# GLA's opening on one Trainium2 core: two weight copies on another engine, two more projection pieces before the decayed keys

## What was changed

In ml, chunks 0 and 1 stay with GpSimd alone; for chunks 2 and 3 ScalarE now makes wH, chunk 2 between the two exponentials of g_E and chunk 3 after the exponential of g_v, and GpSimd only wL. From chunk 4 on nothing differs. TensorE issues 15 pieces instead of 13 before it waits for the decayed keys, and one instead of two behind their transposes, so that 16 pieces, not 15, stand ahead of the recurrence's first scores. The rest of the program order is as it was, so every later place holds the piece that is one further on, and one piece less is left for the end.

```diff
-        def both_loop(pool, name, count=12, per=4):
+        def both_chunk(pool, n, i=0, per=0):
...                                       (the body of both_loop's inner turn, unchanged)
+        def both_loop(pool, name, count=12, per=4, first=0):
             base = CHUNK[name]
-            with pool.Fori(0, count // per) as i:
+            with pool.Fori(first, count // per) as i:
                 for j in range(per):
...
+                    both_chunk(pool, base + j, i, per)
@@ layer_pool
-                for name in ("ml", "df", "merge0"):
+                for j in range(2):
+                    both_chunk(pool, CHUNK["ml"] + j)
+                for j in range(2, 4):
+                    low_chunk(pool, CHUNK["ml"] + j)
+                both_loop(pool, "ml", first=1)
+                for name in ("df", "merge0"):
                     both_loop(pool, name)
@@ gla_act
                 for m in range(2):
                     act.wait_ge(s.g_b_ready, past(s.g_b_ready) + m + 1)
                     act.activation(g_E[:, m, :], g_b[:, m, :], ACT.Exp, scale=1.0 / 16).then_inc(s.g_e, 1)
+                    if m == 0:
+                        act.wait_ge(s.wl_split, CHUNK["ml"] + 2)
+                        high_chunk(act, CHUNK["ml"] + 2)
                 act.wait_ge(s.g_v_ready, past(s.g_v_ready) + 1)
                 act.wait_ge(s.g_e, past(s.g_e) + 2)
                 act.activation(g_b[:, :, :], g_b[:, :, :], ACT.Exp, scale=-1.0 / 16).then_inc(s.g_e, 1)
                 act.activation(g_v[:, :, :], g_v[:, :, :], ACT.Exp, scale=1.0 / 16).then_inc(s.g_e, 1)
+                high_chunk(act, CHUNK["ml"] + 3)
@@ gla_pe
-                fill(13)
+                fill(15)
                 pe.wait_ge(s.g_kd, past(s.g_kd) + 1)
                 to_tokens_pe(pe, TOK["kd"], [A[:, 2 + m, :] for m in range(2)])
-                fill(2)
+                fill(1)
                 pe.wait_ge(s.tok_copied, past(s.tok_copied) + TOK["kd"] + 5)
```

More of the change, by code:

```diff
@@ L557, in low_chunk @@
             turned.then_inc(s.wl_split, 1)
-        def both_loop(pool, name, count=12, per=4):
+        def both_chunk(pool, n, i=0, per=0):
+            pool.wait_ge(s.w_in[n % RAW], w_count(n, i, per))
+            pool.wait_ge(s.chunk_done, n + per * i - (SPLIT - 1))
+            for k in (0, KD // 2):
+                half = slice(k, k + KD // 2)
+                turned = pool.tensor_tensor(wH[n % SPLIT][:, half, :], raw[n % RAW][:, half, :],
+                                            ones[:, 0:1].unsqueeze(1).to_broadcast([P, KD // 2, P]), ALU.mult)
+            turned.then_inc(s.wh_split, 1)
+            pool.wait_ge(s.wh_split, n + 1 + per * i)
+            for k in (0, KD // 2):
+                half = slice(k, k + KD // 2)
+                turned = pool.tensor_tensor(wL[n % SPLIT][:, half, :], raw[n % RAW][:, half, :],
+                                            wH[n % SPLIT][:, half, :].bitcast(F32), ALU.subtract)
+            turned.then_inc(s.wl_split, 1)
+        def both_loop(pool, name, count=12, per=4, first=0):
             base = CHUNK[name]
-            with pool.Fori(0, count // per) as i:
+            with pool.Fori(first, count // per) as i:
                 for j in range(per):
[L564 to L578, removed]
+                    both_chunk(pool, base + j, i, per)
         def w_count(slot_chunk, i, per):
```

## The program it belongs to

```python
xn = _rmsnorm(h, g_mix)
proj = jnp.einsum('bld,de->ble', xn, w_in)      # gq gk gv gr glr | mq mk mv mo mif | dq dk dv
log_a = jax.nn.log_sigmoid(jnp.einsum('blr,re->ble', glr, w_gla_gk) + b_gla_gk) / GLA_GATE_NORM

def step(S, inp):                                # GLA, one chunk of 64 tokens
    qi, ki, vi, gi = inp
    b = jnp.cumsum(gi, axis=-2)
    qg = qi * jnp.exp(b)
    kg = ki * jnp.exp(-b)
    A = jnp.where(mask, jnp.einsum('bhtd,bhsd->bhts', qg, kg), 0.0)
    o = jnp.einsum('bhtd,bhdv->bhtv', qg, S) + jnp.einsum('bhts,bhsv->bhtv', A, vi)
    b_last = b[..., -1:, :]
    kd = ki * jnp.exp(b_last - b)                # GLA's decayed keys
    S = jnp.exp(b_last)[..., 0, :, None] * S + jnp.einsum('bhsd,bhsv->bhdv', kd, vi)
    return S, o
```

## The kernel as it stood

| | |
|---|---|
| time of the kernel before, median of 3 runs | 2327.76 us (2323.2 to 2330.46) |
| the profiled execution: its own time, its span | 2324.61 us, 2322.8 us |
| granted TensorE clock, mean | 0.993 |
| busy: TensorE matmuls | 2247.9 us, 97% |
| busy: GpSimd | 1135.9 us, 49% |
| busy: VectorE | 995.6 us, 43% |
| busy: ScalarE | 666.3 us, 29% |
| share of the chain that ended last: TensorE L630 (the pieces) | 75% |
| the same: GpSimd L576 and L570 (wL, wH of ml, df, merge) | 1% each |

### Profiler output for the unedited kernel

How to read it: one execution, slowest core, us unless ns; L and a number is a source line. 1 busy time by engine, 2 the same in 40 slices (tenths; PEclk the granted TensorE clock), 3 DMA queues, 4 the chain that set the end, 5 groups by cost and what they waited for, 6 DMA issues and landing times.

```text
span 2322.8 us, 43264 instructions
## 1 busy us (share of the span) xinstructions
PE 2247.9 (97%) x17964; PEld 2158.1 (93%) x17964; DVE 995.6 (43%) x1254; ACT 666.3 (29%) x1004; POOL 1135.9 (49%) x765
## 2 busy tenths in 40 slices
PE   7999999998999999999999999999999999999998
PEld 7989898987999999999998989888889999999997
DVE  3262744642454434312625357265234534442234
ACT  3222214342133222222423031233311422222234
POOL 4464545554744434444546545455456434434444
PEclk9999999999999999999999999999999999999999
DMA  5522316235242332233344241331443332222231
GB/s 140 143 56 71 79 46 131 74 91 148 83 130 84 89 90 82 75 88 100 83 118 101 55 103 46 66 124 43 142 123 114 98 91 84 87 86 76 86 97 57
DMA packets 371675, 213.76 MB, mean 92 GB/s; under 512 B 34338, under 2 KB 356998, under 8 KB 370770
## 3 DMA queue, kind: packets, MB, share of 16 engines
q1 hardware_dynamic: 369714, 205.11, 32.2%
q10 hardware_dynamic: 1824, 6.69, 0.8%
HBM read 195.88 MB, written 15.88 MB: 91 GB/s over the span
## 4 chain that ended last, share of the span: by engine, by line
PE 87%; DVE 5%; POOL 2%; ACT 2%; issue 2%; DMA 1%; SPq 0%; DVEq 0%; POOLq 0%; ACTq 0%
PE G L630 75%; PE M L1799 1%; POOL wL L576 1%; POOL wH L570 1%; PE M L1871 1%; PE M L1830 1%; PE M L717 1%; DMA d_V<-in_cache_v 1%; DVE MG L1955 1%; POOL sq L686 1%; PE M L1286 0%; PE M L737 0%; PE M L1595 0%; PE M L1269 0%; PE M L1318 0%
## 5 line engine op out<-in xcount | busy, mean ns | idle before, releaser
L630 PE MATMUL G<-xH,wH 128*128 128x272 f32 x3616 | 777.1, 296 | 22.7 <-DMA d_V<-in_cache_v 6.6
L630 PE MATMUL G<-xH,wL 128*128 128x272 f32 x3616 | 750.8, 289 | 0.0
L630 PE MATMUL G<-xL,wH 128*128 128x272 f32 x3616 | 749.3, 289 | 0.0
L622 POOL TENSOR_TENSOR wL<-raw,wH 128x1024 fp32r<-128x1024 f32 (+2 forms) x186 | 421.1, 2264 | 586.2 <-ACT wH L2051 290.4
L630 PEld LDWEIGHTS G<-xH,wH 128*128 128x128 f32 x3616 | 569.3, 189 | 55.9 <-issue 29.4
L630 PEld LDWEIGHTS G<-xL,wH 128*128 128x128 f32 x3616 | 571.6, 190 | 0.0
L630 PEld LDWEIGHTS G<-xH,wL 128*128 128x128 f32 x3616 | 568.2, 190 | 0.0
L570 POOL TENSOR_TENSOR wH<-raw,ones 128x512 fp32r<-128x512 f32 x240 | 267.1, 1133 | 482.2 <-PE G L630 476.9
L576 POOL TENSOR_TENSOR wL<-raw,wH 128x512 fp32r<-128x512 f32 x240 | 332.6, 1406 | 9.4
L550 ACT ACTIVATE wH<-raw 128x1024 fp32r<-128x1024 f32 (+2 forms) x116 | 105.7, 911 | 324.6 <-PE G L630 302.9
L2051 ACT ACTIVATE wH<-raw 128x1024 fp32r<-128x1024 f32 x82 | 87.0, 1061 | 325.8 <-PE G L630 325.8
(11 more groups left out here) (366 smaller groups left out, 2780.2 us busy)
## 6 DMA issues: line engine op xcount, KB each, us to landing
raw<-in_w_in SPq DMA_DIRECT2D x72, 512.0 KB, 3.9
raw<-in_w_gate SPq DMA_DIRECT2D x48, 512.0 KB, 4.0
raw<-in_w_ffn_gate SPq DMA_DIRECT2D x44, 512.0 KB, 3.8
raw<-in_w_ffn_up SPq DMA_DIRECT2D x44, 512.0 KB, 3.8
raw<-in_w_branch SPq DMA_DIRECT2D x24, 512.0 KB, 3.6
raw<-in_w_ffn_down SPq DMA_DIRECT2D x32, 384.0 KB, 3.4
raw<-in_w_ffn_down SPq DMA_DIRECT2D x32, 320.0 KB, 3.1
d_kr<-in_cache_k SPq DMA_DIRECT2D x32, 256.0 KB, 2.8
```

The costliest lines, as they stand in the source:

```text
L622: pool.tensor_tensor(wL[n % SPLIT][:, 0:kb(j), :], raw[n % RAW][:, 0:kb(j), :], wH[n % SPLIT][:, 0:kb(j), :].bitcast(F32), ALU.subtract).t ...
L630: mm = pe.matmul(G[:, slot, half, 0:HALF], w[n % SPLIT][:, wk, :], x[:, xk, half * HALF:(half + 1) * HALF], start=(start and at == 0 and w ...
```

## A guess before measuring

The prediction took TensorE to set the pace: 5.2 us lost waiting for takes less 2.8 us gained made 2.4 us slower, 2330 us. Range 2323 to 2336 us, with chance 0.87 of staying within 0.3%.

## Measured

The kernel needs nearly the same time, 0.32% more.

| | before | changed |
|---|---|---|
| median of 17 runs each | 2325.4 us | 2333.17 us |
| lowest to highest | 2319.94 to 2330.46 | 2323.26 to 2340.51 |
| ratio | 1 | 1.0032, 95% interval 1.0021 to 1.0043 |
| profiled execution: time, span | 2324.61, 2322.8 us | 2331.72, 2329.9 us |
| TensorE waits for GpSimd's low parts | 6.6 us | 1.7 us |

The change makes the kernel slower by 0.32%, which is 7.4 us (4.9 to 10.0 us by the interval).

The account below looks back on a forecast made before the run.

Parts of the forecast that it names:

- TensorE sets the pace: Whole kernel: TensorE's pieces are the same work before and after, so only its waits can change; no size of its own.
- The two waits for low parts: Each layer, ml chunks 2 and 3: TensorE's 1.08 and 1.55 us waits for GpSimd; both should go in the first layer.
- The wait for g_A: TensorE's 0.85 us wait for VectorE's g_A grows; gains left: 1.8 us first layer, about 1.0 us second.
- The piece behind the sixth state product: Piece at 171.34, now first of chunk 7, needs VectorE's take of chunk 5: new wait of about 0.6 us, both layers.
- the one behind the seventh: Piece at 180.80, now first of chunk 8, needs VectorE's take of chunk 6: new wait of about 2.0 us, both layers.
- The way to the other side: VectorE runs freer, shifted takes cost nothing lasting, removed waits and extra piece come through: 2322.5 us; faster by over 0.3%: 0.05.

## Afterwards

### Why the prediction was right in direction and too small in size

The change let ScalarE make the rounded high parts of two mLSTM weight chunks between its exponentials, and put 16 instead of 15 pieces of the mLSTM projection ahead of GLA's first scores. It made the kernel 7.4 us slower (ratio 1.0032, 1.0021 to 1.0043). The main cause: every later piece (a piece is 12 matmuls of the mLSTM projection) stood one place further on, so TensorE reached the first pieces of chunks 7 and 8 before VectorE had taken the outputs of chunks 5 and 6 out of PSUM. TensorE waited 8.5 us for these takes in two layers, where it had waited for none. Moving the pieces alone, with GpSimd still making both parts of every chunk, brought the same 8.5 us and took 2339.26 us, ratio 1.0066 (1.0050 to 1.0083). With the shift undone behind the first two state products, and all else of the change kept, the 8.5 us were gone and the kernel took 2322.92 us, ratio 0.9994; with the two takes alone put ahead of VectorE's row operations it took 2322.85 us, ratio 0.9989. Against the changed kernel's 1.0032 that is 9 to 10 us from the takes.

- **"TensorE sets the pace; its work is the same, only its waits can change."** Right as far as one profile of each kernel can say. The waits for low parts, for g_A and for takes changed by +6.0 us together, against 7.4 us measured (4.9 to 10.0). The 1.4 us between them lie within the interval, and no cause of theirs is shown.
- **The two waits for low parts go, in the first layer altogether.** Nearly: 1.08 and 1.55 us became 0.28 us and nothing there, and the second layer's 2.8 us became 0.3 us. With the pieces put back and the copies kept, the kernel was 3.3 us faster than before (0.9986, 0.9976 to 0.9995).
- **The wait for g_A grows, so that 1.8 us remain in the first layer and 1.0 us in the second, 2.8 us together.** Near in the sum, not in the split: g_A's wait grew from 0.85 to 2.30 us in the first layer and from 1.3 to 2.3 us in the second, which leaves 2.35 - 1.45 = 0.9 us and 2.5 - 1.0 = 1.5 us, 2.4 us together. The first layer gave half of its 1.8 us and the second more than its 1.0 us; that the sum is near is luck in part.
- **The piece behind the sixth state product waits about 0.6 us for a take, the one behind the seventh about 2.0 us, 5.2 us in two layers.** This is the step that was mis-sized. Both waits came at those places, but with 1.46 and 2.81 us in the first layer, 8.5 us in two layers. The prediction read the takes' places off the trace of the kernel before and held them fixed. They moved, against the pieces: a 4x8 copy ahead of the first take took 0.98 us instead of 0.16 us, a 4x32 subtraction ahead of the second 0.88 instead of 0.17 us. That is 0.8 and 0.7 us, nearly the whole difference of 3.3 us over two layers. In this program GpSimd starts a weight chunk when TensorE finishes an earlier one, so the shift that made the pieces early also put a GpSimd copy (170.70 and 181.68 us) right ahead of these two operations. The move of the pieces alone slowed the two operations to the same 0.98 and 0.88 us; with ScalarE's copies alone, and with the shift undone behind the first two state products, they took 0.16 and 0.17 us.
- **2330 us, between 2323 and 2336, within 0.3%.** The median of 2333.17 us lies in the range, 3.2 us above the forecast. That it is so near is luck in part: 2330 us was counted from 2327.76 us, the median of 3 runs, and over 17 runs the kernel before has 2325.4 us. The difference, forecast as 2.4 us (0.1%), was 7.4 us, and at 0.32% it lies just beyond the bound of 0.3%, which had a chance of 0.08 on that side (the interval, 0.21 to 0.43%, holds the bound).
- **The way to the other side: VectorE runs freer with less GpSimd work beside it, and the shifted takes cost nothing.** It did not come: the takes cost 8.5 us, and VectorE was hardly less busy than before, 54.1 and 53.3 us in the stretches from 100 to 200 and from 1240 to 1340 us of the profiled execution, against 51.9 and 53.5 us.

That the operations were slowed did not cause the loss by itself. In the kernel with the two takes put ahead of them they were just as slow (0.98 and 0.88 us), and no piece waited for a take.

Of the slowing itself, the Trainium skill, page "SBUF — State Buffer", section "Who interferes with whom", states that a VectorE copy which enters a two-port mode, or an instruction with two SBUF inputs against a GpSimd one that reads SBUF, shares a port pair with GpSimd and that the one issued second blocks until the first is finished. The rows agree: the first of GpSimd's two copies began at 170.70 us and the two took 2.04 us together, about 1.02 us each, and VectorE's copy of 0.98 us ended at 171.76 us. The take behind it, with one of its two inputs in PSUM, took its usual 0.72 us (from 171.80) while GpSimd's second copy was still running. No run changed GpSimd's work alone at this place, so the port as the reason is an agreement of rows, not an experiment.

Over the whole span the granted clock accounts for little of the 7.4 us, though it did fall behind the new long waits: in the first layer it was 0.57 in the 4 us from 184 on, mostly at the lower level of 1.2 GHz, and the piece there took 2.8 us (184.98 to about 187.8) where one takes 1.5 us. Stretches of the changed kernel around both places:

```profile
180.00:184.00 4.00, 2.18 (x21) 1.79 (x20) 1.67 (x4) 0.60 (x1) 2.24 (x3) 1.00 0.00 0
184.00:188.00 4.00, 3.02 (x14) 2.80 (x14) 0.72 (x1) 0.00 (x0) 2.33 (x2) 0.57 0.10 18
1328.00:1332.00 4.00, 4.00 (x22) 3.42 (x21) 1.32 (x3) 0.00 (x0) 0.56 (x1) 0.50 0.51 131
```

The columns are the stretch and its length, the busy time of TensorE's matmuls, its weight loads, VectorE, ScalarE and GpSimd, then the granted clock, the DMA share and GB/s. The kernel before had its falls elsewhere, one of them in the first chunk of this same projection:

```profile
108.00:112.00 4.00, 4.00 (x20) 3.17 (x18) 3.77 (x6) 2.95 (x5) 1.88 (x2) 0.82 0.16 34
112.00:116.00 4.00, 4.00 (x27) 4.00 (x26) 3.11 (x4) 3.95 (x4) 0.00 (x0) 0.75 0.33 99
```

So the falls moved more than they grew. Take each stretch of 4 us times one minus its granted clock and add these up: the stretches around the change in the two layers (100 to 200 and 1240 to 1340 us) come to 1.7 us before and 10.3 us changed, but all stretches from 0 to 2320 us to 17.1 us before and 14.8 us changed. Why the rest of the span gave back what these stretches lost is not shown. The mean granted clock was 0.9922 in the 29 later runs of the kernel before and 0.9920 in the 17 runs of the changed one. In those 29 runs 0.001 of clock went with about 1.8 us, so by this estimate 0.0002 stand for about 0.4 us.

### What to carry to other kernels

Filling work that is interleaved by count has two alignments: with what feeds it, and with what empties its buffers. Moving it by one unit to close one gap moves every later unit; list for each later place which release it then needs and where the releasing engine stands, and put the count back behind the gap if one of them comes too late. Here one piece fewer at one place, or two takes ahead of unrelated small operations, was worth 9 to 10 us, more than the gap that the change was aimed at (5.4 us). Nothing shows that the extra pieces ahead of the decayed keys were worth having: ScalarE's copies alone (0.9986, 0.9976 to 0.9995), the whole change with the shift undone (0.9994, 0.9982 to 1.0005) and with the earlier takes (0.9989, 0.9980 to 0.9998) have overlapping intervals. And a position read off the trace of before can move when the work of a third engine moves onto it, as GpSimd's did here.

### What the runs showed of the hardware that was not expected

- A VectorE copy of 4x8 elements took 0.98 us in both layers when a GpSimd weight copy had begun just ahead of it, and 0.16 us otherwise; a subtraction of 4x32 took 0.88 against 0.17 us. This held in all kernels whose pieces were shifted there (the changed one, the pieces alone, the earlier takes). The price was close to what was left of GpSimd's instruction of about 1.02 us (2.04 us for two), several times what either small operation takes alone.
- Runs of one kernel differ by more than this change is worth: the kernel before took 2318.72 us at a mean granted clock of 0.996 and 2331.36 us at 0.990. A wait of 2.81 us was followed by a fall of the clock in both layers of the changed kernel; waits of 2.30 us for g_A were followed by one at 140 us in the changed kernel (0.57 from 140 to 144 us), and by none there (1.00) in the kernel with the shift undone behind the first two state products.
